# Corner products of a triangular inverse: 64 by 64 products against 32 by 32 diagonal sub-blocks

## The edit

For levels 2 to 16 each chunk's corner product of 64 by 64 becomes two products, one for each diagonal sub-block of 32 by 32; the blocks off the diagonal are not written. Level 32 stays as it is. The reads of PSUM and the masks are the same.

```diff
-            corner.append(squares_tensor(L, hh, lambda *at: [(square(B.nt, *at), square(B.ti, *at))]))
+            if lv < 32:
+                ps = L.next_bank()
+                for bank_free, count in L.bank_frees:
+                    L.eng.wait_ge(bank_free, count)
+                for tt in range(TT):
+                    for q in range(2):
+                        for p in range(2):
+                            c = (TT * hh + tt) * CH + 32 * q
+                            s = slice(64 * p + 32 * q, 64 * p + 32 * q + 32)
+                            last = L.eng.matmul(ps[s, tt * CH + 32 * q:tt * CH + 32 * q + 32], B.nt[s, c:c + 32], B.ti[s, c:c + 32], start=True, stop=True)
+                last.then_inc(L.bank_full, 1)
+                corner.append(L.read_out)
+            else:
+                corner.append(squares_tensor(L, hh, lambda *at: [(square(B.nt, *at), square(B.ti, *at))]))
```

## What the kernel has to compute

```python
def step(S, inp):
    w_t, k_t, v_t, kk_t, a_t = inp[:5]
    sa = jnp.einsum('bhvk,bhk->bhv', S, -kk_t)
    S = (S * w_t[:, :, None, :] + sa[..., None] * (kk_t * a_t)[:, :, None, :]
         + v_t[..., None] * k_t[:, :, None, :])
    y = jnp.einsum('bhvk,bhk->bhv', S, inp[5]) if len(inp) == 6 else None
    return S, y
```

## Where the time went without the edit

| what | value |
| --- | --- |
| time, median of 3 runs | 4187.14 us (4180.54 to 4193.31) |
| profiled execution: time | 4180.58 us |
| profiled execution: span | 4178.2 us, 80819 instructions |
| TensorE busy (PE) | 3711.2 us, 89% of the span |
| VectorE, ScalarE, GpSimd busy | 1542.8, 926.6, 910.3 us |
| granted TensorE clock, mean | 0.942 |

### Its profile

How to read it: one execution, slowest core, us unless ns; L and a number is a source line. 1 busy time by engine, 2 the same in 40 slices (tenths; PEclk the granted TensorE clock), 3 DMA queues, 4 the chain that set the end, 5 groups by cost and what they waited for, 6 DMA issues and landing times.

```text
span 4178.2 us, 80819 instructions
## 1 busy us (share of the span) xinstructions
PE 3711.2 (89%) x35670; PEld 2623.3 (63%) x35670; DVE 1542.8 (37%) x2712; ACT 926.6 (22%) x1484; POOL 910.3 (22%) x662
## 2 busy tenths in 40 slices
PE   8897799878877989989999989859999999988997
PEld 3354455533324567658888855438888888846885
DVE  3246421221124655423333440204445555523333
ACT  2032011111112134322111121312233232203221
POOL 0002100011111000013223220025454444404441
PEclk9997899979989999999999989979999999989999
DMA  4207044159970100021111113420000000011221
GB/s 167 91 31 306 11 162 170 72 212 357 369 280 26 41 11 1 27 95 51 61 61 68 74 51 123 170 90 4 14 13 14 14 13 14 3 56 59 108 101 41
DMA packets 64585, 379.12 MB, mean 91 GB/s; under 512 B 12906, under 2 KB 12906, under 8 KB 26352
## 3 DMA queue, kind: packets, MB, share of 16 engines
q1 hardware_dynamic: 40032, 291.52, 17.9%
q0 software_dynamic: 20608, 68.82, 4.2%
q10 hardware_dynamic: 3600, 13.63, 0.9%
HBM read 380.21 MB, written 44.04 MB: 102 GB/s over the span
## 4 chain that ended last, share of the span: by engine, by line
PE 78%; DVE 6%; DMA 5%; POOL 4%; ACT 3%; issue 2%; SPq 0%; DVEq 0%; ACTq 0%; POOLq 0%
PE psum L449 31%; PE psum L461 7%; PE psum L462 7%; PE psum L463 7%; PE psum L619 4%; DMA arena<-in_wall 3%; PE psum L1866 2%; PE psum L2595 2%; PE psum L497 2%; PE psum L2582 2%; PE psum L537 2%; PE psum L638 2%; PE psum L1893 1%; PE psum L2884 1%; PE psum L2560 1%
## 5 line engine op out<-in xcount | busy, mean ns | idle before, releaser
L449 PE MATMUL psum<-arena,ring 128*128 128x512 f32 (+2 forms) x2176 | 797.9, 527 | 15.3 <-DVEq L3661 7.6
L449 PE MATMUL psum<-arena 64*64 64x64 f32 (+4 forms) x14024 | 645.8, 237 | 48.5 <-POOL arena L2818 22.9
L449 PEld LDWEIGHTS psum<-arena,ring 128*128 128x128 f32 (+1 forms) x2176 | 410.5, 189 | 401.0 <-issue 367.3
L449 PEld LDWEIGHTS psum<-arena 64*64 64x64 f32 (+2 forms) x14024 | 519.7, 141 | 142.6 <-issue 105.5
L477 POOL TENSOR_TENSOR ring_low<-ring,slab_high 128x2048 fp32r<-128x2048 f32 x66 | 304.0, 4620 | 1260.0 <-ACT slab_high L470 1259.9
L461 PE MATMUL psum<-h_high,slab_high 128*128 128x512 f32 (+1 forms) x1056 | 377.7, 358 | 23.1 <-DVE h_low L2251 16.7
L462 PE MATMUL psum<-h_low,slab_high 128*128 128x512 f32 (+1 forms) x1056 | 376.0, 356 | 0.0
L463 PE MATMUL psum<-h_high,ring_low 128*128 128x512 f32 (+1 forms) x1056 | 375.7, 356 | 0.0
L461 PEld LDWEIGHTS psum<-h_high,slab_high 128*128 128x128 f32 x1056 | 200.9, 190 | 56.9 <-issue 15.0
L1866 PE MATMUL psum<-arena 128*64 128x512 f32 x768 | 189.5, 648 | 36.8 <-DMA arena<-in_wall 35.2
L463 PEld LDWEIGHTS psum<-h_high,ring_low 128*128 128x128 f32 x1056 | 201.1, 190 | 28.4
(11 more groups left out here) (341 smaller groups left out, 4826.3 us busy)
## 6 DMA issues: line engine op xcount, KB each, us to landing
ring<-in_wall SPq DMA_DIRECT2D x181, 1024.0 KB, 5.0
arena<-in_wall SPq DMA_DIRECT2D x96, 1024.0 KB, 12.1
moe_rows<-arena POOLq DMA_DIRECT2D x2, 6144.0 KB, 61.2
arena<-moe_rows ACTq DMA_DIRECT2D x24, 512.0 KB, 8.4
moe_out<-arena POOLq DMA_DIRECT2D x24, 512.0 KB, 8.9
arena<-spill POOLq DMA_DIRECT2D x8, 1024.0 KB, 5.0
spill<-arena POOLq DMA_DIRECT2D x2, 3072.0 KB, 17.6
filters<-arena POOLq DMA_DIRECT2D x2, 2048.0 KB, 6.6
```

What stands on the lines that cost most here:

```text
L449: last = L.eng.matmul(out, a, b, start=(i == 0), stop=(i == len(pairs) - 1))
```

## Forecast, written ahead of the run

The prediction took TensorE to set the pace where the change acts: 91.5 us added, less 9.6 for the mask wait and 22.9 of slack, leaves 59 us, about 4245 us, 8 times in 10 between 4180 and 4268.

## Timing with the edit

Run time went up by 2.3%.

The changed kernel took 4284.05 us (median of 4 runs, 4271.68 to 4290.43) against 4190.23 us before, a ratio of 1.0226 with a 95% interval of 1.0184 to 1.0269: 94 us slower.

What follows compares the result with a forecast made beforehand.

Steps and rivals of the forecast that it cites:

- the side: Whole kernel: the changed kernel slower by over 0.3%, chance 0.62.
- A record keeps its pace of about 29 ns: TensorE's corner products, levels 2 to 16: 96 small records replace 48 at unchanged pace, so a level gains 1.43 us.
- 91.5 us of added TensorE time: TensorE in the inverse: 1.43 us more in each of 64 levels, 91.5 us in sum.
- 9.6 us back, since the wait for the mask goes away: Group behind the corners: the second head's longer corner covers VectorE's mask read, saving 0.15 us a level, 9.6 us.
- Up to 22.9 us back from slack behind GpSimd: End of every second unit: levels behind VectorE's scan and GpSimd's preparation have slack, absorbing at most 22.9 us.
- The strongest way to be faster, about 4165 us, by a quarter of the load time: Corners: weight load sets the pace; 0.7 us a level, mask read returns about half. Faster by over 0.3%: chance 0.18.
- the sum: Whole kernel: 91.5 less 9.6 less 22.9 leaves 59 us more, about 4245 us.

## Afterwards

### Why the forecast had the side right and the cause wrong

The main cause of the 94 us is TensorE's clock. In the recurrence the granted clock fell from 0.97 to 0.82 of full speed, and a group of 24 untouched records then took 1.28 us in place of 0.70. With the sub-block products kept as they are and one wide product (128 rows, 128 weight columns, 256 moving columns) set ahead of each head's corner, the clock came back to 0.96 and the kernel took 4224.72 us, a loss of 42 us in place of 94 for more work. With the 32 by 32 weights kept and 64 moving columns instead of 32 it took 4208.44 us at 0.96, a loss of 23 us.

The forecast's steps:

- **A record keeps its pace of about 29 ns, so twice as many records cost twice the time.** This is the step that failed. 96 records of 32 by 32 took 1.08 us with their tail, 11 ns each, against 1.61 us for 48 of 64 by 64. The forecast took the pace from groups that all had 64 weight columns and read the missing effect of the moving columns as a fixed price per record. With 64 weight columns kept and the moving columns halved, 96 records took 2.97 us, 31 ns each, so a record has no fixed price. Products with 32 weight columns and 64 rows went as fast as with 32 rows (1.09 us), and with 64 moving columns they took 1.54 us. Whether it is the narrower weights or the four tiles taken in turn, where the large products have two, no run separates. The Trainium skill, page "TensorE: Matmul & The Clock Gate", section "Back-to-back issue gap", gives about 25 ns as a floor for matmuls of 1 to 64 columns; the 11 ns here lie well below it, and the measurement decides. The Trainium skill, page "TensorE: Matmul & The Clock Gate", section "Part 3: Packing small matmuls — row/col tiling", says that tiles in different parts of the array run side by side; the pace here, 11 ns a record with four tiles taken in turn, agrees with it in kind.
- **91.5 us of added TensorE time.** At the full clock there was none: a level's corners became 0.54 us shorter, at most 35 us in all. The term that carried the forecast had the wrong sign.
- **9.6 us back, since the wait for the mask goes away.** This step failed too, as it hung on the first. The wait grew: TensorE's waits for VectorE's masked read went from 18.8 us in 22 waits to 24.0 us in 31, as shorter corners hide less. Behind VectorE's scan the stop went from 1.15 us to 1.46, and at corners that follow products with two moving columns (L2658) from 0.23 to 0.77.
- **Up to 22.9 us back from slack behind GpSimd.** The row was misread: 20.6 us of it are one stop ahead of the first unit, which the change does not reach (21.4 us in the changed kernel), and only 2.3 us lie in the recurrence. Those 2.3 us are gone, and no more could be had.
- **The strongest way to be faster, about 4165 us, by a quarter of the load time.** Its mechanism was nearer to what happened on TensorE than the forecast's own, and its mask read that takes back half of the gain was there, at level 8 even 0.43 of the 0.54 us; but it too left the clock out. No term of the prediction was about the clock, and the profile's clock line, at 9 in nearly every slice of the recurrence, was taken as given.

That the side came out right is therefore luck and no support for the sum. The sum did fit another kernel: with the count of records doubled at unchanged weights the time was 70 us over the kernel before, against 59 in the forecast, and the clock stayed at 0.96.

What brings the clock down is not settled by a run, but the traces point to stops of TensorE, which the shorter corners lengthen. In the kernel before, TensorE stops for 1.15 us behind one level's corners in a unit, until VectorE's scan lets the masked read through. Fifteen such stops began at the full clock; six were followed by a fall within 7 us, and six of the seven falls in the recurrence stand behind one. In the changed kernel the fifteen longest stops, 1.00 to 1.56 us, were all followed by a fall; nine of the other ten falls stand behind stops of 0.61 to 0.86 us. The other kernels fit. With 64 rows in each small product, and with sub-blocks at only two of the levels, the longest wait for the masked read was 1.5 us again and the clock 0.82 and 0.86. With the wide product it was 0.2 us, with 64 moving columns 1.1 as in the kernel before, and with the doubled records at unchanged weights there was none; the clock was 0.96 in all three. With every small product issued twice (4429.18 us, clock 0.82) TensorE stopped for up to 2.5 us, 89 us in all, most likely for instructions.

The small products may have a part of their own. No run kept their 32 rows, 32 weight columns and 32 moving columns with stops as short as before and no other work added. And a stop is not needed: with the doubled records at unchanged weights five falls came with none in the 7 us ahead, each behind twelve records that move two columns each. Ruled out is only that 32 weight columns bring the clock down by themselves (64 moving columns past them kept it), or 32 moving columns by themselves (64 weight columns kept it).

### What to carry to other kernels

When a product is cut into smaller ones, take their price from rows that have the same number of weight columns as well as moving columns; where no row has them, the pace is unknown and belongs in the range. Where a group hides another engine's work, a shorter group leaves the wait longer. Then ask separately what the new mix and its stops do to TensorE's clock, and look first at instructions that the change did not touch: if they have become longer, look at the granted clock before the edit's own work. A faster group can make a kernel slower, and a little more work in it can make it faster again.

### What the runs showed of the hardware that was not expected

Stops of TensorE of little more than a microsecond stood ahead of most falls of the granted clock to 0.50: of the stops of 1.15 us in the kernel before six of fifteen were followed by one, of those of 1.00 to 1.56 us in the changed kernel all fifteen. It also fell without any stop: in five places of the kernel with doubled records, with TensorE busy all of the 7 us ahead. Small products with four tiles in turn ran at 11 ns a record. And with 192 of them for one level TensorE had stops of up to 2.5 us, 89 us in all, that no semaphore or engine explains; those over 0.5 us each ended 1.20 to 1.61 us behind a transfer of instructions.
